# The small projection of p moved from expert 26 to the router's stretch, with 14 load buffers instead of 16

### What is the reference?

```python
x = x + jnp.matmul(merged, w_out)
x = x + hier_moe(rms_norm(x, g_ffn), ...)           # router, then 32 experts, D_EXPERT = 512
gate = jax.nn.sigmoid(jnp.matmul(rms_norm(x, g_ple), w_ple_gate))
x = x + gate * jnp.matmul(p_i, w_ple_proj)          # the small projection of p
return rms_norm(x, g_final)
# hier_moe, per expert: hid = silu(xb @ w_gate[e]) * (xb @ w_up[e]);  y = hid @ w_down[e]
```

### What does the change do?

p and its weights are loaded first of all slot loads. TensorE turns p and makes three of the eight 128 x 512 tiles right behind the logits, one more behind the ranks, one between the first gathering and its turning, and three before the first expert; ScalarE copies them out, through banks 5 and 6. The result stays in the "v" region for the whole expert stage, so "v" and "rope" are load slots no more.

```diff
--- before.py
+++ after.py
@@ -37,7 +37,7 @@
 RAW = 4
 SPLIT = 3
 AHEAD = 2
-SLOTS = 16
+SLOTS = 14
 FIRST = 64
 NOVER = 4 * S // (P + 1)
 OOB = 1 << 20
@@ -213,11 +213,11 @@
     return out
 
 
-PROJ_E = 26
+PROJECTED = (3, 4, 5)
 EXPERT_HALVES = expert_halves()
 SLOT_REGION = [("qk", 0), ("qk", 1)] + [("raw", (N_FRONT - RAW + k) % RAW) for k in range(RAW)]
 SLOT_REGION += [(r, n % SPLIT) for n in range(N_FRONT - SPLIT, N_FRONT) for r in ("whi", "wlo")]
-SLOT_REGION += [("hi", 0), ("lo", 0), ("v", 0), ("rope", 0)]
+SLOT_REGION += [("hi", 0), ("lo", 0)]
 assert len(SLOT_REGION) == SLOTS
 PLE_GATE = [(n, i) for n in range(2) for i in range(2)]
 
@@ -227,28 +227,15 @@
 
 
 
-    order = []
-    for h in EXPERT_HALVES:
-        if h == ("gate", PROJ_E + 2, 0):
-            order += [("p", 0, 0), ("ple_proj", 0, 0)]
-        order.append(h)
-    order += [("ple_gate", n, i) for n, i in PLE_GATE]
+    order = [("p", 0, 0), ("ple_proj", 0, 0)] + EXPERT_HALVES + [("ple_gate", n, i) for n, i in PLE_GATE]
     queue = collections.deque((k, 0) for k in range(SLOTS))
-    place, high, used, count, last = {}, {}, 0, [0] * SLOTS, False
-
-    def take():
+    place, high, used, count = {}, {}, 0, [0] * SLOTS
+    for h in order:
         k, need = queue.popleft()
-        while last and SLOT_REGION[k][0] in ("v", "rope"):
-            k, need = queue.popleft()
-        return k, need
-
-    for h in order:
-        last = last or h == ("gate", PROJ_E - 2, 0)
-        k, need = take()
         count[k] += 1
         place[h] = (k, need, count[k])
         if h[0] == "ple_gate":
-            high[h] = take()
+            high[h] = queue.popleft()
         else:
             used += 1
             queue.append((k, used))
@@ -596,8 +583,6 @@
                 sp.wait_ge(lo_done, N_FRONT - RAW + n - 2 + 1)
             elif SLOT_REGION[n][0] in ("whi", "wlo") and n < 2 + RAW + 2 * (SPLIT - 1):
                 sp.wait_ge(half_started, N_FRONT - SPLIT + 2 + (n - 2 - RAW) // 2)
-            elif SLOT_REGION[n][0] in ("v", "rope"):
-                sp.wait_ge(logits_done, 1)
             else:
                 filled(sp, ("out", 1, "tile", NT - 1))
             if what == "p":
@@ -830,6 +815,40 @@
         for s in FRONT:
             front_step(s)
 
+        def weights(slot_n, k):
+            return slot[slot_n][:].rearrange("p (k n) -> p k n", k=k)
+
+        def loaded(e, what, h):
+            k, _, count = PLACE[what, e, h]
+            pe.wait_ge(slot_loaded[k], 16 * count)
+            return k
+
+        def turn_p():
+
+            loaded(0, "p", 0)
+            for i in range(PLE // P):
+                for t in range(NT):
+                    mm = pe.transpose(bank[5 + i][:, t * P:(t + 1) * P], pin[:, t, i * P:(i + 1) * P], ident)
+                mm.then_inc(p_turned, 1)
+
+        def project(first, last):
+
+            pe.wait_ge(pt_copied, PLE // P)
+            w = weights(loaded(0, "ple_proj", 0), PLE // P)
+            for n in range(first, last):
+                m, t = n // NT, n % NT
+                if n >= 2:
+                    pe.wait_ge(proj_done, n - 1)
+                for k in range(PLE // P):
+                    mm = pe.matmul(bank[5 + n % 2], pt[:, k, t * P:(t + 1) * P], w[:, k, 512 * m:512 * m + 512],
+                                   start=k == 0, stop=k == PLE // P - 1)
+                mm.then_inc(proj_filled, 1)
+            if last == 2 * NT:
+                pe.wait_ge(proj_filled, 2 * NT)
+                pe.sem_inc(half_used, 2)
+
+        turn_p()
+        project(0, PROJECTED[0])
         pe.wait_ge(halves_made, 2)
         pe.wait_ge(top_done, 1)
         pe.matmul(bank[1][:, 0:NT * NE], before_half[:], member_half[:], start=True, stop=False)
@@ -873,8 +892,6 @@
             else:
                 pe.wait_ge(x_copied, 2 * q)
                 pe.wait_ge(xt_done, 2 * q)
-            if q == PROJ_E // 2 + 2:
-                pe.wait_ge(proj_done, 2 * NT)
             if q in (4, 5):
                 pe.wait_ge(member_f, q - 3)
             if q in (6, 7):
@@ -912,14 +929,6 @@
                 mm = pe.transpose(h_turns(n_rows)[:, k, :], small[0:n_rows, 1, k:FE:FE // P], ident[0:n_rows, 0:n_rows])
             mm.then_inc(done, 1)
 
-        def weights(slot_n, k):
-            return slot[slot_n][:].rearrange("p (k n) -> p k n", k=k)
-
-        def loaded(e, what, h):
-            k, _, count = PLACE[what, e, h]
-            pe.wait_ge(slot_loaded[k], 16 * count)
-            return k
-
         def gate_up(e):
             ps = bank[2 + e % 2]
             for h in range(2):
@@ -939,6 +948,8 @@
             ps = bank[5 + e % 2]
             if e >= 2:
                 pe.wait_ge(y_done, e - 1)
+            else:
+                pe.wait_ge(proj_done, 2 * NT)
             for h in range(2):
                 w = weights(loaded(e, "down", h), 2)
                 for k in range(2):
@@ -948,28 +959,11 @@
                     mm = pe.matmul(ps[FIRST:2 * FIRST, :], left, w[:, k, 512:1024], start=first, stop=last)
                 mm.then_inc(half_used, 1)
 
-        def project():
-
-            loaded(0, "p", 0)
-            for i in range(PLE // P):
-                for t in range(NT):
-                    mm = pe.transpose(bank[(1, 7)[i]][:, t * P:(t + 1) * P], pin[:, t, i * P:(i + 1) * P], ident)
-                mm.then_inc(p_turned, 1)
-            pe.wait_ge(pt_copied, PLE // P)
-            w = weights(loaded(0, "ple_proj", 0), PLE // P)
-            for n in range(2 * NT):
-                m, t = n // NT, n % NT
-                if n >= 2:
-                    pe.wait_ge(proj_done, n - 1)
-                for k in range(PLE // P):
-                    mm = pe.matmul(bank[(1, 7)[n % 2]], pt[:, k, t * P:(t + 1) * P], w[:, k, 512 * m:512 * m + 512],
-                                   start=k == 0, stop=k == PLE // P - 1)
-                mm.then_inc(proj_filled, 1)
-            pe.wait_ge(proj_filled, 2 * NT)
-            pe.sem_inc(half_used, 2)
-
+        project(PROJECTED[0], PROJECTED[1])
         gather(0)
+        project(PROJECTED[1], PROJECTED[2])
         turn_x(0)
+        project(PROJECTED[2], 2 * NT)
         gate_up(0)
         list_slots()
         gather(1)
@@ -987,8 +981,6 @@
                 turn_x(e // 2 + 2)
             if e in (3, 5, 7, 9):
                 count_members((e - 3) // 2)
-            if e == PROJ_E:
-                project()
 
         pe.wait_ge(over_list, 2)
         n_over = pe.value_load(over[0:1, 16:17], min_val=0, max_val=NOVER)
@@ -1164,6 +1156,18 @@
             if s in (("turn", "h", 3), ("turn", "h", KD - 1)):
                 split_high(act, 0 if s[2] == 3 else 1)
 
+        def turn_p():
+
+            for i in range(PLE // P):
+                act.wait_ge(p_turned, i + 1)
+                act.copy(pt[:, i, :], bank[5 + i]).then_inc(pt_copied, 1)
+
+        def project(first, last):
+
+            for n in range(first, last):
+                act.wait_ge(proj_filled, n + 1)
+                act.copy(proj_sb[:, n // NT, n % NT, :], bank[5 + n % 2]).then_inc(proj_done, 1)
+
         def square_half(h, t):
             drained(act, ("out", h, "tile", t))
             act.activation(small[:, t, :], xres[:, t, h * 512:(h + 1) * 512], ACT.Square, accum_out=ssq[:, h, t:t + 1]
@@ -1201,14 +1207,6 @@
         ins.then_inc(gexp_done, 1)
         act.wait_ge(e2_done, 1)
         act.activation(rs_small[:, 3 * NT:4 * NT], rs_small[:, 2 * NT:3 * NT], ACT.Exp).then_inc(gexp_done, 1)
-        def project():
-            for i in range(PLE // P):
-                act.wait_ge(p_turned, i + 1)
-                act.copy(pt[:, i, :], bank[(1, 7)[i]]).then_inc(pt_copied, 1)
-            for n in range(2 * NT):
-                act.wait_ge(proj_filled, n + 1)
-                act.copy(proj_sb[:, n // NT, n % NT, :], bank[(1, 7)[n % 2]]).then_inc(proj_done, 1)
-
         def gate_split_high(m):
             k, _, count = PLACE[("ple_gate",) + PLE_GATE[m]]
             act.wait_ge(g_tail_in, 16)
@@ -1240,7 +1238,9 @@
                 act.wait_ge(x_gathered, 2 * q + h + 1)
                 act.copy(x_rows[:, h * 512:(h + 1) * 512], bank[(1, 7)[h]]).then_inc(x_copied, 1)
 
+        project(PROJECTED[0], PROJECTED[1])
         copy_rows(0)
+        project(PROJECTED[1], 2 * NT)
         act.dma_start(g_tail[:], g_ple[0].rearrange("(k p) -> p k", p=P), allow_slow_non_contiguous=True).then_inc(g_tail_in, 16)
         act.wait_ge(slots_set, 3)
         silu(0)
@@ -1674,7 +1672,7 @@
                 overflow_list()
             if e in (3, 5, 7, 9):
                 overflow_part((e - 3) // 2)
-            if e == PROJ_E + 2:
+            if e == NE - 4:
                 for t in range(NT):
                     dve.wait_ge(x_gathered, NE)
                     dve.tensor_tensor(xres[:, t], x1_lo[:, t].bitcast(F32), x1_hi[:, t].bitcast(F32), ALU.add).then_inc(x1_back, 1)
```

### What does the profiler show before the change?

How to read it: one execution, slowest core, us unless ns; L and a number is a source line. 1 busy time by engine, 2 the same in 40 slices (tenths; PEclk the granted TensorE clock), 3 DMA queues, 4 the chain that set the end, 5 groups by cost and what they waited for, 6 DMA issues and landing times.

```text
span 1104.0 us, 12247 instructions
## 1 busy us (share of the span) xinstructions
PE 1013.2 (92%) x4748; PEld 630.7 (57%) x4748; DVE 387.7 (35%) x873; ACT 309.1 (28%) x541; POOL 75.7 (7%) x79
## 2 busy tenths in 40 slices
PE   2989999999998999999699999999999998999496
PEld 2766788667667888878544444444444433443275
DVE  5233499662564242341612111111111110112654
ACT  5243333443443222222311111111111111211464
POOL 0111202100000000000200000000000000000300
PEclk8999899999999999999799999999999999999788
DMA  8322223101103232154579999999999999999501
GB/s 295 115 77 77 70 84 82 39 1 39 38 1 127 103 100 91 39 221 160 229 299 420 420 420 421 421 420 420 420 421 420 419 422 420 417 421 406 222 20 58
DMA packets 57482, 256.58 MB, mean 232 GB/s; under 512 B 11070, under 2 KB 11710, under 8 KB 32336
## 3 DMA queue, kind: packets, MB, share of 16 engines
q1 hardware_dynamic: 49600, 248.78, 56.6%
q0 software_dynamic: 2560, 4.20, 1.0%
q10 hardware_dynamic: 5264, 2.80, 0.9%
HBM read 249.47 MB, written 10.49 MB: 235 GB/s over the span
## 4 chain that ended last, share of the span: by engine, by line
PE 84%; DMA 6%; DVE 5%; ACT 2%; issue 1%; POOL 0%; SPq 0%; ACTq 0%; POOLq 0%; DVEq 0%
PE psum L654 34%; PE psum L931 10%; PE psum L947 9%; PE psum L932 8%; PE psum L893 5%; DMA slot<-in_w_up 5%; PE psum L795 4%; PE psum L642 3%; PE psum L648 3%; PE psum L912 2%; PE psum L902 1%; PE psum L965 1%; PE psum L784 1%; DVE ht L1666 1%; DVE ple_gate_lo L1647 1%
## 5 line engine op out<-in xcount | busy, mean ns | idle before, releaser
L931 PE MATMUL psum<-slot,xt 128*64 128x512 f32 x512 | 226.2, 594 | 3.9 <-DMA slot<-in_w_up 3.2
L932 PE MATMUL psum<-slot,xt 128*64 128x512 f32 x512 | 226.3, 594 | 0.0
L654 PE MATMUL psum<-w_hi,act_hi 128*128 128x512 f32 x416 | 164.9, 396 | 4.5 <-DVE act_lo L1373 3.7
L654 PE MATMUL psum<-w_hi,act_lo 128*128 128x512 f32 x416 | 163.3, 393 | 0.0
L654 PE MATMUL psum<-w_lo,act_hi 128*128 128x512 f32 x416 | 163.1, 392 | 0.0
L947 PE MATMUL psum<-slot,ht 128*64 128x512 f32 x256 | 116.7, 598 | 16.6 <-DVE ht L1666 16.6
L1666 DVE COPY ht<-psum 128x256 f32<-128x256 f32 x32 | 13.6, 425 | 332.5 <-PE psum L912 332.5
L948 PE MATMUL psum<-slot,ht 128*64 128x512 f32 x256 | 116.7, 598 | 0.0
L522 DVE TENSOR_TENSOR w_lo<-raw,w_hi 128x2048 fp32r<-128x2048 f32 (+1 forms) x31 | 69.9, 2259 | 132.2 <-ACT w_hi L517 132.2
L931 PEld LDWEIGHTS psum<-slot,xt 128*64 128x64 f32 x512 | 68.4, 137 | 83.2 <-issue 81.3
L932 PEld LDWEIGHTS psum<-slot,xt 128*64 128x64 f32 x512 | 68.4, 137 | 59.4 <-issue 59.4
(11 more groups left out here) (253 smaller groups left out, 1282.8 us busy)
## 6 DMA issues: line engine op xcount, KB each, us to landing
slot<-in_w_gate SPq DMA_DIRECT2D x64, 1024.0 KB, 18.2
slot<-in_w_up SPq DMA_DIRECT2D x64, 1024.0 KB, 19.9
slot<-in_w_down SPq DMA_DIRECT2D x64, 1024.0 KB, 20.4
raw<-in_w_in SPq DMA_DIRECT2D x22, 1024.0 KB, 5.0
raw<-in_w_out SPq DMA_DIRECT2D x4, 1024.0 KB, 5.0
slot<-in_w_ple_gate SPq DMA_DIRECT2D x4, 1024.0 KB, 19.2
pair_in<-pair_rows SPq DMA_DIRECT2D x4, 1024.0 KB, 7.9
rows_tok<-in_x SPq DMA_DIRECT2D x4, 512.0 KB, 6.8
```

What stands on the lines that cost most here:

```text
L654: mms = [pe.matmul(ps, a, b, start=first and n == 0, stop=last and n == 2) for n, (a, b) in enumerate(ops)]
L931: mm_g = pe.matmul(ps[FIRST:2 * FIRST, :], left, g[:, k, :], start=first, stop=last)
L932: mm_u = pe.matmul(ps[0:FIRST, :], left, u[:, k, :], start=first, stop=last)
```

### How long did it take before?

| | |
|---|---|
| median of 3 runs | 1108.64 us |
| the profiled execution's own time | 1105.94 us |
| its span | 1104.0 us |
| TensorE matmuls (PE) busy | 1013.2 us, 92% |
| PEld / DVE / ACT / POOL busy | 630.7 / 387.7 / 309.1 / 75.7 us |
| mean granted TensorE clock | 0.972 |
| moved by DMA | 256.58 MB, mean 232 GB/s |

### What happened to the run time?

Change in run time: +0.54%.

The changed kernel is slower: 1.0054 times the kernel before, 95% interval 1.0039 to 1.0068, that is 6.0 us more. Medians of 11 runs each are 1115.88 and 1108.76 us. Some runs, near 1150 us, were disturbed; they count in the medians, but in none of the ratios and spreads given here.

The account below looks back on a forecast made before the run. Weight transfers were taken to bound the experts: 436 us from 580 us put the last weights near 1016.5 us, TensorE's end at 1019.5 us. Gaining 4.4 of 15.8 us with an unchanged tail gave 1104.2 us, range 1099.5 to 1109.0.

Parts of the forecast that it names:

- the first gathering: Before the experts: part of the projection fills the router's 7.4 us without matmuls, so this gets about 3 us shorter.
- when the last weights land: End of the expert stage: 179.5 + 4.2 MB left after 580 us take 436 us, so near 1016.5 us.
- Bytes moved while the slots are exchanged: Before 580 us: 12 halves (12.6 MB) lie ready, the projection ends near 555 us, and perhaps 9.2 MB more come.
- the clock, which the prediction said should stay up: While the router chooses: granted clock, 0.59 there before, should stay up as projection work fills part of 7.4 us.
- Fewer idle gaps: Stretch up to 580 us: with these, perhaps 9.2 MB of weights come, against 8.4 MB before.
- When a half counts as landed: End of the weight stream: bytes left over transfer rate gave the last landing, near 1012 us before, 1016.5 us after.
- 12 us: End of the experts in the kernel before: last weights reckoned to land this far ahead of TensorE's end.
- the tail "stays as it is": Behind the expert stage: the rest of the kernel keeps its length, so 4.4 us of 15.8 are gained.
- expert 0 start 4 to 5 us later: Start of the expert stage: five of eight tiles, 1.75 us each, still stand before the first expert.
- The way to the other side: Expert stage: with 14 slots the queue runs dry, some 0.3 us per expert; last weights 10 us later, 1114 us.

### Why was the prediction wrong?

The forecast was 1104.2 us, 4.4 us faster. The kernel became 6.0 us slower.

**What was right.** The prediction said that the weights, not TensorE, set the end of the experts, so that only little of the 16 us that the projection takes on TensorE can be gained. With the projection's work left out of the kernel before, loads and slots unchanged, the time fell by 0.23% only (0.08 to 0.38%), 2.5 us. It also said that TensorE would end 3 us behind the last weights (it was 3.4 us), that the first gathering would get 3 us shorter (3.7 us instead of 6.7), and that two slots fewer mean less weight data ready.

**The main cause.** The two load slots. With 14 slots instead of 16, and the projection left behind expert 26, the kernel before becomes 0.47% slower (0.31 to 0.62%), 5.2 us. With 16 slots given back to the changed kernel (the projected p is then overwritten, the work on it the same) it is as fast as the kernel before: ratio 1.0002 against 1.0054. So the slots cost 5 to 6 us from either side, and the early projection, with its slots aside, changes nothing that can be measured (-0.12 to +0.16%). The waits of TensorE on weights show it too, if kernels with the projection at the same place are compared: with two slots fewer they grow from 3.2 to 7.0 us where it stays behind expert 26, and from 10.3 to 14.4 us where it is early. A slot holds 1.05 MB, 2.5 us at 421 GB/s; what does not lie ready when the queue starts to run without a break is missing at its end, for nothing later makes it up: an expert takes 14.9 us of transfer, and TensorE needs about 14.2 us (550 to 1024 us in the kernel before, less the projection and the waits on weights, over 32 experts).

**The step that failed: when the last weights land.** Everything else in the sum hung on this. The profiled run of the changed kernel was already 3.98 us later at the router, ahead of everything that the change touches; its times are taken here with this shift off. The prediction said that the last weights land at 1016.5 us and TensorE ends the experts at 1019.5 us. They landed at 1028.3 - 3.98 = 1024.3 us, and it ended at 1031.72 - 3.98 = 1027.7 us, 8.2 us late: 0.4 us since it was 3.4 us behind the weights and not 3, the rest since two terms of the landing were mis-sized:

1. *Bytes moved while the slots are exchanged.* The prediction let 9.2 MB of weights come from 549 to 580 us. In the same stretch, 553 to 584 us in the changed kernel, nothing came up to 560.8 us, and then 285 GB/s for 7.2 us, 387 GB/s for 11 us and 262 GB/s for 5 us, 7.6 MB in all. The missing 1.6 MB are 3.8 us. Some 0.6 MB of it is that the projection gives its two slots back later, at 560.8 us, 556.8 us with the shift off, where 555 us were forecast. TensorE waits 2.3 us for ScalarE's copies of the turned p, and the clock, which the prediction said should stay up, falls in this wait to 0.50 and stays there until 544.5 us: single matmuls take up to 1222 ns instead of 590, and the first three tiles take 8.0 us instead of the 5.25 us that the prediction counted. The other 1.0 MB is the rate from then on. "Fewer idle gaps" would have meant 9.2 MB in 25 us, 368 GB/s; it was 329 GB/s, hardly more than the 321 GB/s of the kernel before, for slots still came free in bursts: from 568.9 to 579.2 us no load could be issued.

2. *When a half counts as landed.* The prediction divided bytes by rate and took the result as the landing of the last half. When expert 31's last up half landed, at 1018.3 us, 416 GB/s over 457.5 us, 190.3 MB, had been moved since 560.8 us. The 176 halves up to it that weren't ready by then are 184.6 MB and the scattered results 4.1 MB. So about 1.7 MB of halves that are needed only later had already been moved, and this one landed some 4 us after the moment that the division gives. The kernel before shows the same: the division gives 1012 us for its last half, and it landed at 1016.6 us. So the weights were 7.2 us ahead of TensorE's end there, not the "12 us" of the prediction. The Trainium skill, page "DMA: Bandwidth & Descriptors", section "Queues, rings and completion order", says that one transfer is split across up to 16 rings and that completion isn't first in, first out. The surplus of 1.7 MB fits that, but which engine was late wasn't measured here.

**A third step: the tail "stays as it is".** It became 2.4 us longer, since the scattering of the last expert's rows took 6.31 us instead of 3.92. It takes 6.1 and 6.2 us in the two other profiled kernels that start the projection early or leave it out, where the last weights land 3.4 us ahead of the last result, and 3.96 us with 14 slots alone, where the projection behind expert 26 lets the weights run ahead (7.2 us). In the slow ones more of the gate weights, which are loaded behind the last expert, is still to come: the last of them land 7.7 us after the scattering starts, in the quick ones 2.3 us. The same section of the Trainium skill says that each DMA engine serves its queues in turn, a packet at a time; the traces agree in that the scattering is slower but isn't held until the gate weights are in.

The terms sum up: 3.8 + 4.0 + 0.4 + 2.4 = 10.6 us, and the forecast, 4.4 us faster against 6.0 us slower, was 10.4 us too low.

The prediction also let expert 0 start 4 to 5 us later; it was 6.9 us. That by itself cost nothing: with 16 slots and the early projection expert 0 started 6 us later than before, and the time was that of the kernel before.

**The way to the other side.** The prediction named 1114 us as its strongest way to a slower time, by the queue running dry between bursts of releases, 0.3 us per expert, so that the last weights come 10 us later. The time came out so, and the last weights did come 7.8 us later, but not by this mechanism: from 650 to 1000 us the transfers ran at 421 GB/s, as before. The loss was at the start and at the end, not per expert, so the match is luck.

**Why the late projection was nearly free.** While TensorE works 16 us on the projection, weights keep coming at 422 GB/s. In the kernel before and in the one with 14 slots alone this refills what the experts had drawn down: all waits on weights (3.2 and 7.0 us) fall ahead of it, none behind it, and the last weights land 7.2 us ahead of the last result. In the kernels without it there, TensorE still waits 5.5 to 7.1 us on weights after 967 us, and the weights are 3.4 us ahead. That also says what there was to gain: about 7.2 - 3.4 = 3.8 us, of which the slower scattering takes some 2.3 us back; 2.5 us were measured when the work was left out. With 14 slots and no projection at all, TensorE waited 14.5 us for weights, and the kernel was 0.14% slower than before (0 to 0.28%). By its stages it should have been 0.6 us faster; the 2 us between stay open.

Open, too, is what made the front part of the four other kernels whose profiles are read here 3 to 4 us later than in the profiled run of the kernel before. The rows show only where a part of it arises: from 70 to 112 us the clock was granted at 0.98 in that run, at 0.84 to 0.88 in the others. Single runs of the kernel before lie between 1103.1 and 1112.2 us, so one profile isn't enough to call it an effect.

### What carries over to other kernels?

Where a stream of weights and TensorE are within a few per cent of each other, work on TensorE in the middle of the stream isn't a cost of its own length: the stream catches up behind it. Before it is moved away, ask what the buffers that its result needs are worth: here two of 16 slots of 1.05 MB, 5 us of transfer. Count the bytes that lie ready when the stream fills up, and those that come until it runs without a break, since they, not the waits seen in the profile before, set when it ends. And read from the profile before when its last transfer landed, rather than dividing bytes by the rate: here that alone would have shown a margin of 7.2 us in place of 12.

### What did the runs show of the hardware?

A half of 1.05 MB takes 2.5 us at 421 GB/s, but late in the changed kernel, with the queue full, it landed 27 to 32 us after it was issued, and by the bytes moved, parts of later halves had arrived ahead of it. A landing time worked out as bytes over rate was 4.6 us too early at the end of the stream in the kernel before, and about 4 us too early in the changed kernel.

A scattering of one expert's rows took 3.9 to 4.0 us where the loads queued beside it were in 2.3 us after its start, and 6.1 to 6.3 us where they were in only 7.7 us after it.

In the changed kernel the granted clock fell to 0.50 0.7 us into a wait of TensorE of 2.3 us, and stayed there for 6.8 us, 5.2 us of them with TensorE busy without a gap. In the kernel with the same order and 16 slots the same wait of 2.3 us had only 3.4 us at 0.50. In the kernel before, the 7.4 us without matmuls began a stretch of 13.7 us at 0.50 (533.5 to 547.2 us). The prediction filled this idle time to keep the clock up; filled but for 2.3 us, the clock still fell, for half as long.
